# Attention outputs transposed by DMA, last convolution taps one group earlier, cache rows ahead of the late modulation

**Profiler page.** One profiled execution on the slowest core, in us unless ns is written; L12 is line 12 of the kernel. 1 busy time (PEld: TensorE's weight loads), 2 busy tenths in 40 slices (PEclk: granted clock), 3 DMA queues, 4 the chain that ended last, 5 costly groups with the idle time before them and its releaser, 6 DMA issues.

```text
span 1441.4 us, 22660 instructions; the slowest of 8 cores (1428.5 to 1441.4 us)
## 1 busy us (share of the span) xinstructions
PE 1333.1 (92%) x7660; PEld 695.5 (48%) x7660; DVE 688.4 (48%) x1257; ACT 504.3 (35%) x1122; POOL 109.8 (8%) x208
## 2 busy tenths in 40 slices
PE   1577999998989899889999999999999999999997
PEld 1333445444545455544445555555555445555443
DVE  1467557543656577642233334962122552212486
ACT  1576456432445455431211112981111001111233
POOL 3000100000000000011110120010000002000000
PEclk9778999998999999999999999999999999999999
DMA  9736401206211111154342366532223006222222
GB/s 173 212 117 154 52 9 30 52 2 59 51 23 23 23 23 23 23 96 73 52 74 38 62 102 135 179 68 37 40 35 44 1 1 103 36 40 35 59 103 110
DMA packets 42797, 92.66 MB, mean 64 GB/s; under 512 B 5206, under 2 KB 8166, under 8 KB 42684
## 3 DMA queue, kind: packets, MB, share of 16 engines
q0 software_dynamic: 29264, 53.02, 24.9%
q1 hardware_dynamic: 13420, 38.20, 8.2%
HBM read 133.95 MB, written 10.25 MB: 100 GB/s over the span
## 4 chain that ended last, share of the span: by engine, by line
PE 74%; ACT 9%; DMA 5%; DVE 5%; issue 5%; POOL 0%; ACTq 0%; DVEq 0%; SPq 0%; POOLq 0%
PE psum L464 72%; ACT sb_arena L447 6%; DMA sb_wring<-wfm 2%; DVE sb_arena L450 2%; PE psum L467 2%; ACT sb_tmpB L447 2%; DMA sb_wring<-w_in 1%; ACT sb_rstd L447 1%; DMA sb_wring<-w_mod 1%; DVE sb_arena L454 1%; DVE sb_arena L458 1%; DMA sb_arena<-xm 1%; DVE sb_tmpB L458 0%; POOL sb_wring L437 0%; DVE sb_arena L455 0%
## 5 line engine op out<-in xcount | busy, mean ns | idle before, releaser
L464 PE MATMUL psum<-sb_arena,sb_wring 128*128 128x384 bf16 (+3 forms) x4448 | 837.5, 347 | 11.5 <-DVE sb_arena L461 10.1
L464 PEld LDWEIGHTS psum<-sb_arena,sb_wring 128*128 128x128 bf16 x4448 | 430.1, 98 | 385.3 <-issue 44.2
L464 PE MATMUL psum<-sb_wring,sb_arena 128*128 128x512 bf16 (+2 forms) x1596 | 350.4, 378 | 4.3 <-DMA sb_wring<-w_in 4.3
L447 ACT ACTIVATE sb_tmpB<-psum 128x384 f32<-128x384 f32 (+1 forms) x264 | 139.6, 532 | 606.3 <-PE psum L464 576.1
L450 DVE TENSOR_TENSOR sb_arena<-psum,sb_tmpB 128x384 bf16<-128x384 f32 (+5 forms) x254 | 148.6, 587 | 324.6 <-PE psum L464 306.1
L464 PEld LDWEIGHTS psum<-sb_wring,sb_arena 128*128 128x128 bf16 (+1 forms) x1596 | 155.8, 99 | 184.0 <-issue 7.4
L437 POOL DMA_DIRECT2D sb_wring<-wfm x140 | 75.3, 545 | 912.5 <-PE psum L464 769.0
L450 DVE TENSOR_TENSOR sb_tmpB<-psum,sb_tmpB 128x384 f32<-128x384 f32 (+2 forms) x80 | 47.8, 598 | 171.0 <-PE psum L464 170.5
L450 DVE TENSOR_TENSOR sb_arena<-psum,sb_arena 128x512 f32<-128x512 f32 (+2 forms) x106 | 72.6, 685 | 35.3 <-PE psum L464 35.1
L447 ACT ACTIVATE sb_arena<-sb_arena 128x1024 bf16<-128x1024 f32 (+2 forms) x60 | 60.5, 1010 | 76.7 <-DVE sb_arena L450 61.8
L467 PE MATMUL psum<-sb_identb,sb_arena 128*128 128x128 bf16 (+2 forms) x636 | 58.4, 234 | 24.6 <-DVE sb_arena L454 22.1
(11 more groups left out here) (94 smaller groups left out, 582.3 us busy)
## 6 DMA issues: line engine op xcount, KB each, us to landing
sb_wring<-wfm POOLq DMA_DIRECT2D x140, 256.0 KB, 6.1
sb_arena<-xm SPq DMA_DIRECT2D x29, 512.0 KB, 5.5
sb_arena<-xp SPq DMA_DIRECT2D x16, 512.0 KB, 8.2
ym<-sb_arena SPq DMA_DIRECT2D x16, 512.0 KB, 2.7
sb_wring<-w_ffn_out POOLq DMA_DIRECT2D x22, 256.0 KB, 4.6
sb_wring<-w_in POOLq DMA_DIRECT2D x16, 256.0 KB, 9.7
sb_wring<-w_mod POOLq DMA_DIRECT2D x16, 256.0 KB, 7.8
sb_wring<-w_o POOLq DMA_DIRECT2D x8, 256.0 KB, 8.0
```

What stands on the lines that cost most here:

```text
L447: return P.op("act", lambda e: e.activation(out=out, in_=in_, func=func, **kw), reads=reads, writes=writes)
L464: return P.op("pe", lambda e: e.matmul(out, lhsT=lhsT, rhs=rhs, start=start, stop=stop), reads=reads, writes=writes)
```

**Old kernel.**

| | before |
|---|---|
| time, median of 3 (us) | 1438.56 (1438.42 to 1439.32) |
| profiled execution, time (us) | 1442.98 |
| profiled execution, span of its slowest core (us) | 1441.4 |
| spans of the 8 cores (us) | 1428.5 to 1441.4 |
| mean granted TensorE clock by core | 0.969 to 0.979 |
| PE busy | 1333.1 us, 92% |
| DVE busy | 688.4 us, 48% |
| ACT busy | 504.3 us, 35% |
| chain that ended last, by engine | PE 74%, ACT 9%, DMA 5%, DVE 5%, issue 5% |

**Task.**

```python
z = h @ w_in                         # q, k, v, g, a, cb, cc, ch, ga, gb
S, o = gla_recurrence(q, k, v, la, S0)           # 4 heads, 128 x 256 state
o = rmsnorm_per_head(o) * gla_norm_g * silu(g)   # "og" in the kernel
y_a = o @ w_gla_out
conv, new_buf = causal_conv(cc * ch, conv_prev, conv_w, conv_b)  # width 3
y_b = (cb * conv) @ w_conv_out
m = (sigmoid(ga) * y_a + sigmoid(gb) * y_b) @ w_o
x = x + g1 * m                       # g1, g2: parts of c @ w_mod + b_mod
x = x + g2 * ((silu(gt) * upv) @ w_ffn_out)
# new_buf, the last two rows of cc * ch of each stream, is an output too
```

**Patch.**

`gla_C` no longer issues eight TensorE transposes into a PSUM bank and a VectorE copy out of it; it issues one transposing DMA from SBUF to SBUF on the SP queue, for each tile. In `conv_gen` the taps of group 4 are computed right after those of group 3, ahead of group 3's `cb` matmuls. The two `cache_out` generators stand ahead of `mod_tm_gen`.

```diff
+        def dmat(out, in_, reads, writes):
+            return P.op("sp", lambda e: e.dma_start_transpose(out=out, in_=in_), reads=reads, writes=writes, dma=True)
...
         def gla_C(t):
             c0, R = tile_cols(t)
             oi = gst[t]["og"]
-            bT = mbank()
-            for k in range(KT):
-                tr(psb(bT)[:, k * 128:k * 128 + R], ogb[oi][0:R, k * 128:(k + 1) * 128], identb[0:R, 0:R], [r_ogb[oi], r_identb], [r_ps[bT]])
-            cp(ogT[:, :, c0:c0 + R], psb(bT).rearrange("p (k r) -> p k r", k=KT)[:, :, 0:R], [r_ps[bT]], [r_og[t]])
+            dmat(ogT[:, :, c0:c0 + R], ogb[oi][0:R, :], [r_ogb[oi]], [r_og[t]])
...
                 for g in range(4):
                     cu(g)
-                    cx, r_cx = taps(g)
+                    tp = taps(g)
+                    if g == 3:
+                        tp4 = taps(4)
                     yield
-                    cv(g, cx, r_cx)
-                    if g == 3:
-                        cx, r_cx = taps(4)
+                    cv(g, *tp)
                     yield
-                cv(4, cx, r_cx)
+                cv(4, *tp4)
                 yield
...
-        spread([(y_gen(ybank), 80), (chain(mod_tm_gen(), cache_out(ulastS, ...), cache_out(ulastP, ...), mod_fm_gen(...)), 46)])
+        spread([(y_gen(ybank), 80), (chain(cache_out(ulastS, ...), cache_out(ulastP, ...), mod_tm_gen(), mod_fm_gen(...)), 46)])
```

More of the change, by code:

```diff
@@ L1299, in ybank @@
             return rot("ybank", 6)
-        spread([(y_gen(ybank), 80), (chain(mod_tm_gen(), cache_out(ulastS, 4, r_ulastS, cs_o, ybank), cache_out(ulastP, 2, r_ulastP, cp_o, ybank), mod_fm_gen([(2, 3, 2), (3, 4, 3)], ybank)), 46)])
+        spread([(y_gen(ybank), 80), (chain(cache_out(ulastS, 4, r_ulastS, cs_o, ybank), cache_out(ulastP, 2, r_ulastP, cp_o, ybank), mod_tm_gen(), mod_fm_gen([(2, 3, 2), (3, 4, 3)], ybank)), 46)])
         for t in range(17):
```

**Estimate beforehand.** The prediction took TensorE to bound the kernel in the attention stage; savings of 7.5, 5 and 3.5 us summed to 16 us, to 1422.5 us. It predicted 1423 us, between 1412 and 1437.

**Outcome.** Faster: a run takes 0.96% less time than it did.

| | before | after |
|---|---|---|
| time, median (us) | 1438.94 | 1425.97 |
| ratio to before, 95% interval | | 0.9904 (0.9884 to 0.9923) |
| spans of the 8 cores (us) | 1428.5 to 1441.4 | 1419.1 to 1424.0 |
| PE busy, slowest core (us) | 1333.1 | 1322.3 |
| DVE busy, slowest core (us) | 688.4 | 677.9 |

The kernel is 13.0 us faster.

What follows compares the result with a forecast made beforehand.

Steps and rivals of the forecast that it cites:

- this term: Attention stage: TensorE's eight transposes of a tile, 0.44 us, go away; 17 tiles make 7.5 us.
- the second term: Channel block's end and stage's end: earlier group 4 taps and one fewer user of shared PSUM banks save 5 us.
- The third term: First `w_mod` row, TensorE's 3.81 us wait: cache rows ahead let the row land before use; counted as 3.5 us.
- the DMAs keep pace: Transposes of `gla_F` tiles: nearly 30 us until the buffer is wanted, against 9.7 us for a plain 256 KB load.

**Why the prediction was right, and which step failed.**

The main cause of the 13.0 us is TensorE's own time for the transposes, about 7.6 us of them: the attention stage lost 9.4 us, of which 1.8 us are idle time. TensorE was the full engine of the attention stage, and eight transposes of 0.44 us in all for each of 17 tiles, 7.5 us, were taken from its queue. With the DMA transposes alone the stage went from 259.9 to about 251 us. With the whole change but the eight transposes issued on TensorE as well, it went back from 250.5 to 258.9 us, though VectorE was still spared its copies. The prediction had this term right: 7.5 us forecast, 7.9 us less busy on the core that was compared.

The step that failed is the second term: that TensorE's wait of 4.1 us at the end of a channel block, of which the stage has two, comes from convolution taps that are computed late, so that earlier taps and one user of the shared banks fewer would save 5 us with the slow clock behind it. The waits became 3.6 us and the slow matmuls stayed. The term was also added up wrongly: its parts, 4.1 us of wait, 1.5 us of slow clock and 1.6 us at the end of the stage, make 7.2 us and not 6, and the second wait of the stage is not in them. With taps and cache rows moved and the transposes on TensorE, TensorE's idle time in the stage was 15.4 us, the same as in the kernel before. The 1.8 us by which the idle time did fall came with the DMA transposes: alone, they bring it to 13.6 us. With the transposes on both engines, so with the bank's user back, it was 14.2 us; how the rest divides is open. What holds TensorE there is a PSUM bank. The product that frees it, of the convolution's last frame group (group 4), stands on VectorE, in program order, behind `gla_F`, which scales the attention outputs of a tile, and `gla_F` waits for a scale from ScalarE. The taps' move took work from in front of `gla_F` on VectorE and put work in front of that scale on ScalarE. With group 4's matmuls and their product issued one step earlier, ahead of `gla_F`, both waits went, two of 0.6 us for `gla_F` itself took their place, the stage fell from 250.5 to 240.3 us, and the kernel took 1417.0 us. The profile of before had shown this order. VectorE's timeline ahead of the wait that ended at 489.05 us, core 0: the last taps, the mask, `gla_F`, and only then the product that TensorE waited for.

```profile
484.94 0.67 DVE L458 SCALAR_TENSOR_TENSOR sb_tmpB<-sb_arena,sb_vecs,sb_tmpB 128x64 f32<-128x64 f32 x2 [0.64 <-ACT sb_tmpB L447]
485.53 0.68 DVE L450 TENSOR_TENSOR sb_arena<-psum,sb_maskT 128x512 bf16<-128x512 f32 x1
486.13 2.23 DVE L458 SCALAR_TENSOR_TENSOR sb_arena<-psum,sb_rstdo,sb_arena 128x256 bf16<-128x256 f32 x4
488.29 0.61 DVE L450 TENSOR_TENSOR sb_arena<-psum,sb_tmpB 128x448 bf16<-128x448 f32 x1
```

The third term held. The cache rows ahead of the late modulation were forecast to save 3.5 us; the stretch from `y_gen` to `w_o` lost 3.8 us at the median in the whole change, and 2.5 us with this part alone. TensorE's idle time there, 2.1 to 5.5 us by core and nearly all of it the wait for the `w_mod` row, became 0.6 to 1.1 us of waits for VectorE, and 1.7 us at the median with this part alone.

That the DMAs keep pace was right with much to spare. A tile's transpose starts when `gla_F` ends. In the DMA records of the trace its last packet ends 2.3 us after the issue at the median and 6.3 us at most, while its buffer is wanted again only two `gla_F` later, and these are over 12 us apart. The Trainium skill ("VectorE: DVE Perf Modes", section "The three transpose paths") gives 1309 ns for one 128x128 block by DMA; worked out from it, eight in a row would be an estimated 10.5 us. The trace shows 2.3 us for eight in one DMA, so that figure of the Trainium skill can't be multiplied.

The sum was 16 us where 13.0 us were measured. The two right terms were 11 us of it and brought about 11.4 (7.6 in the attention stage, 3.8 in `y_gen`); the failed one was counted as 5 us, and 1.8 came in its place by another way. That the forecast came close in spite of it is owed to its small share of the sum.

**What to carry to other kernels.**

Work taken off a full engine is worth its own length if what replaces it runs with slack: price it by the rows, then check how long the replacement may take before its buffer is wanted. For a wait on a PSUM bank, find the instruction that frees it and read what stands before it on its engine, and what that waits for; moving work that merely stands nearby can shift the delay to another queue. Count with a wait what the clock loses behind it: here two waits of 3.6 us were worth 10 us of their stage, more than all the transposes.

**What the runs showed that was not expected.**

- A transposing DMA of 128x1024 bf16 from SBUF to SBUF is short. It goes out as 1024 packets of 256 bytes, which end 2.3 us after the issue, 1.1 to 1.2 us of it before the first packet; SP spends 1.22 us on the issue. Of the 136 on the eight cores 30 took 3 to 6.3 us; 20 of these overlapped packets of weight loads, as did 4 of the 106 shorter ones. What held up the other 10 is open.
- The clock does not always fall after the same pause. With taps and cache rows alone, TensorE stood 3.65 us at the same place on cores 0 and 1. Behind it eight matmuls of 450 columns took 3.00 us on core 0, at a granted clock of 0.52, and 1.68 us on core 1, at 1.00. With two later places of the kind it made 4.5 us between the stages of these cores (260.1 and 255.6 us), whose idle times were equal (15.3 and 15.4 us).
